# The final layer norm of a transformer step with a mixture of experts: TensorE forms the last tile's sum, VectorE's last residual moves ahead of a centring, and one last store takes the place of two

## What was changed

- The last expert's rows are stored by one scatter of 128 x 1024 once both halves are copied; the list for half rows is gone.
- ScalarE makes two diagonal matrices of the last tile's two gates. `sum_last` on TensorE multiplies the last tile's two rows by them and adds them in PSUM banks 0 and 1, four products in the program, each two instructions. It stands between `gated(2)` and `gated(3)`, and waits until tile 0's centring and squares have left those banks. `weight_rows(4)` on ScalarE and `add_rows(4)` on VectorE are gone, and `gate_rows(4)` reads PSUM.
- VectorE's residual of the last tile stands ahead of the centring of tile 3, not behind it.
- ScalarE's scaling of tile 3 stands behind the last tile's squares and root, not ahead of them.
- The loads of the first norm's gain and shift count on one semaphore, which VectorE waits for once.

```diff
--- before.py
+++ after.py
@@ -195,7 +195,6 @@
         sil = uni[:, 8192:8192 + 3 * DE].rearrange("p (b n) -> p b n", b=3)
         lists = cols[:, 32:32 + 2 * (NE + MORE)].bitcast(i32).rearrange("p (a e) -> p a e", a=2)
         list_s, list_d = lists[:, 0, :], lists[:, 1, :]
-        list_last = cols[:, 84:86].bitcast(i32)
         list_t = cols[:, 86:86 + NE + MORE]
         slot_f = uni[:, 9510:9510 + 2 * NT]
         hgT_hi = act_hi[:, 0:2 * D].rearrange("p (b k t) -> p b k t", b=2, k=KD)
@@ -209,6 +208,7 @@
         fin_v = raw[:, 0, :].rearrange("p (a d) -> p a d", a=4)
         fin_y = uni[:, 0:NT * 2 * D].rearrange("p (n a d) -> p n a d", n=NT, a=2)
         alpha_id = uni[:, 11264:11264 + P]
+        gate_diag = raw[:, 1, 0:2 * P].rearrange("p (c t) -> p c t", c=2)
         nmax = small[:, 68:84].rearrange("p (b n) -> p b n", b=2)
         rsum = small[:, 8:24].rearrange("p (b n) -> p b n", b=2)
         rinv = small[:, 84:100].rearrange("p (b n) -> p b n", b=2)
@@ -318,7 +318,7 @@
         s_zero = sem("zeros_ready")
         s_g0h = sem("first_rows_hi_half_ready")
         s_g0l = sem("first_rows_lo_half_ready")
-        s_x1b = sem("x1_shift_loaded")
+        s_last_sum = sem("gate_diagonals_and_last_sum_ready")
         s_o0 = sem("first_expert_one_hot_ready")
         s_h2t = sem("h2_transposed")
         s_h2c = sem("h2_T_ready")
@@ -369,7 +369,7 @@
         s_aid = sem("alpha_identity_ready")
         s_x1 = sem("x1_ready")
         s_xg = sem("x1_times_gain")
-        s_x1g = sem("x1_gain_loaded")
+        s_x1g = sem("x1_gain_and_shift_loaded")
         s_sq = sem("squares_summed")
         s_fz = sem("final_rows_with_residual")
         s_fu = sem("final_rows_times_gain")
@@ -577,14 +577,14 @@
             sp.dma_start(fin_v[:, 2, :], dap(ins["ln2_g"], 0, [[0, P], [1, D]])).then_inc(s_fv, 16)
             sp.wait_ge(s_hgt, NE - 1)
             sp.dma_start(x1_gain, dap(ins["ln1_g"], 0, [[0, P], [1, D]])).then_inc(s_x1g, 16)
-            sp.dma_start(x1_shift, dap(ins["ln1_b"], 0, [[0, P], [1, D]])).then_inc(s_x1b, 16)
+            sp.dma_start(x1_shift, dap(ins["ln1_b"], 0, [[0, P], [1, D]])).then_inc(s_x1g, 16)
             sp.dma_start(fin_v[:, 3, :], dap(ins["ln2_b"], 0, [[0, P], [1, D]])).then_inc(s_fv, 16)
             sp.wait_ge(s_olo, NE)
             sp.wait_ge(s_slot, 1)
             sp.wait_ge(s_rows_all, 1)
             sp.wait_ge(s_yst[0], 16 * (NE // 2))
             sp.wait_ge(s_yst[1], 16 * (NE // 2 - 1))
-            sp.wait_ge(s_yl, 32)
+            sp.wait_ge(s_yl, 16)
             for n, t in enumerate(T_ORDER):
                 if n == 2:
                     sp.wait_ge(s_xg, NT)
@@ -676,12 +676,10 @@
                 pool.indirect_dma_start(y_dram, bass.IndirectOffsetOnAxis(ap=list_d[:, c:c + 1], axis=0), y_sb[:, c % 2, :], None,
                                         bounds_check=2 * PAGE - 1, oob_is_err=False).then_inc(s_yst[c % 2], 16)
 
-            def store_last(h):
-                pool.wait_ge(s_ya, NE + h)
-                pool.indirect_dma_start(y_dram.rearrange("r (h d) -> (r h) d", h=2),
-                                        bass.IndirectOffsetOnAxis(ap=list_last[:, h:h + 1], axis=0),
-                                        y_sb[:, 1, h * CH:(h + 1) * CH], None,
-                                        bounds_check=4 * PAGE - 1, oob_is_err=False).then_inc(s_yl, 16)
+            def store_last():
+                pool.wait_ge(s_ya, NE + 1)
+                pool.indirect_dma_start(y_dram, bass.IndirectOffsetOnAxis(ap=list_d[:, NE - 1:NE], axis=0), y_sb[:, 1, :], None,
+                                        bounds_check=2 * PAGE - 1, oob_is_err=False).then_inc(s_yl, 16)
 
             for c in range(1, NE + 4):
                 if c < NE:
@@ -691,8 +689,7 @@
                         nc.gpsimd.memset(small[:, 102:103], 0.0).then_inc(s_gi, 1)
                 if 4 <= c < NE + 3:
                     store_rows(c - 4)
-            for h in range(2):
-                store_last(h)
+            store_last()
             more = overflow_chunks(pool)
             with pool.If(more > 0):
                 pool.wait_ge(s_lc, 3)
@@ -1076,7 +1073,7 @@
             with act.If(more > 0):
                 act.wait_ge(s_hot, 2)
                 act.wait_ge(s_lt, 1)
-                act.wait_ge(s_yl, 32)
+                act.wait_ge(s_yl, 16)
                 with act.Fori(0, more) as i:
 
                     e = act.value_load(over_i[0:1, bass.ds(i + 1, 1)], min_val=0, max_val=NE - 1)
@@ -1114,7 +1111,7 @@
             def squares(n):
 
                 act.wait_ge(s_var, NT + n + 1)
-                act.wait_ge(s_fz, n + 1)
+                act.wait_ge(s_fz if n < NT - 1 else s_last_sum, n + 1 if n < NT - 1 else 3)
                 squared = fin_y[:, n, 1, :]
                 if n < NT - 1:
                     z = PS[:, 2 * n:2 * n + 2, :].rearrange("p a n -> p (a n)")
@@ -1133,16 +1130,19 @@
 
             nc.scalar.activation(small[:, 92:93], eps, ACT.Sqrt)
             act.wait_ge(s_slot, 1)
+            act.wait_ge(s_wlo, E0 + NE)
+            act.wait_ge(s_wlp, NE)
+            for c in range(2):
+                a = nc.scalar.activation(gate_diag[:, c, :], ident, ACT.Copy, scale=gates[:, c, NT - 1:NT])
+            a.then_inc(s_last_sum, 1)
             for n in range(3):
                 weight_rows(n)
             for n in range(NT):
-                if n == NT - 1:
-                    scaled_rows(n - 1)
                 squares(n)
                 deviation(n)
-                if n + 3 < NT:
+                if n + 3 < NT - 1:
                     weight_rows(n + 3)
-                if 1 <= n < NT - 1:
+                if n >= 1:
                     scaled_rows(n - 1)
 
 
@@ -1571,8 +1571,6 @@
                 dve.wait_ge(s_g0h, h + 1)
                 V.tensor_tensor(hgT_lo[:, 0, ks, :], PS[:, h, :].rearrange("p (k t) -> p k t", k=4),
                                 hgT_hi[:, 0, ks, :].bitcast(fp32), ALU.subtract).then_inc(s_g0l, 1)
-            for h in range(2):
-                V.tensor_scalar(list_last[:, h:h + 1], PS[:, 7, NE - 1:NE], 2.0, 2.0 * AWAY + h, ALU.mult, ALU.add)
             V.tensor_scalar(list_d[:, 0:NE], PS[:, 7, 0:NE], AWAY, None, ALU.add).then_inc(s_lc, 1)
             dve.wait_ge(s_gi, 1)
             first_wlo_quarter(6).then_inc(s_wlp, 1)
@@ -1713,9 +1711,14 @@
 
             def gate_rows(n):
 
-                dve.wait_ge(s_fs, n + 1)
                 y1 = fin_y[:, n, 0, :]
-                V.tensor_tensor_reduce(out=y1, in0=y1, in1=fin_v[:, cond_of(T_ORDER[n]), :], scale=1.0, scalar=0.0,
+                if n < NT - 1:
+                    dve.wait_ge(s_fs, n + 1)
+                    rows_sum = y1
+                else:
+                    dve.wait_ge(s_last_sum, 2)
+                    rows_sum = PS[:, 0:2, :].rearrange("p a n -> p (a n)")
+                V.tensor_tensor_reduce(out=y1, in0=rows_sum, in1=fin_v[:, cond_of(T_ORDER[n]), :], scale=1.0, scalar=0.0,
                                        op0=ALU.mult, op1=ALU.add, accum_out=moe_sum[:, n:n + 1]).then_inc(s_fm, 1)
 
             def mean(n):
@@ -1730,13 +1733,19 @@
                 V.scalar_tensor_tensor(out=fin_y[:, n, 1, :], in0=z, scalar=neg_mean[:, n:n + 1], in1=fin_v[:, 2, :],
                                        op0=ALU.add, op1=ALU.mult).then_inc(s_fu, 1)
 
+            def last_residual():
+
+                n = NT - 1
+                dve.wait_ge(s_fm, NT)
+                V.scalar_tensor_tensor(out=fin_y[:, n, 1, :], in0=x1[:, T_ORDER[n], :], scalar=ALPHA, in1=fin_y[:, n, 0, :],
+                                       op0=ALU.mult, op1=ALU.add).then_inc(s_last_sum, 1)
+
             def last_tile():
 
                 n = NT - 1
                 b = (NT + n) % 2
                 u, z = fin_y[:, n, 0, :], fin_y[:, n, 1, :]
-                V.scalar_tensor_tensor(out=z, in0=x1[:, T_ORDER[n], :], scalar=ALPHA, in1=u, op0=ALU.mult, op1=ALU.add).then_inc(s_fz, 1)
-                dve.wait_ge(s_fz, NT)
+                dve.wait_ge(s_last_sum, 3)
                 link(V.scalar_tensor_tensor(out=u, in0=z, scalar=neg_mean[:, n:n + 1], in1=fin_v[:, 2, :], op0=ALU.add, op1=ALU.mult))
                 inverse(NT + n)
                 for h in range(2):
@@ -1745,11 +1754,10 @@
                                            op1=ALU.add).then_inc(s_finl, 1)
 
             V.tensor_scalar(alpha_id, ident, ALPHA, None, ALU.mult).then_inc(s_aid, 1)
-            dve.wait_ge(s_x1g, 16)
+            dve.wait_ge(s_x1g, 32)
             dve.wait_ge(s_xn, NT)
             for t in T_ORDER:
                 V.tensor_tensor(x1[:, t, :], x1[:, t, :], x1_gain, ALU.mult).then_inc(s_xg, 1)
-            dve.wait_ge(s_x1b, 16)
             dve.wait_ge(s_xg, NT)
             for n, t in enumerate(T_ORDER):
                 V.tensor_tensor_reduce(out=x1[:, t, :], in0=x1[:, t, :], in1=x1_shift, scale=1.0, scalar=0.0, op0=ALU.add,
@@ -1762,8 +1770,10 @@
                 if n < NT:
```

(21 more changed lines are left out.)

## The program it belongs to

```python
gate = sum(one_hot(ids, N_EXPERTS) * w[..., None], axis=1)     # two experts per token
hid = einsum("nd,edf->nef", t, w_exp_in)
a, up = split(hid, 2, axis=-1)
act = silu(a) * up * gate[:, :, None]
moe = einsum("nef,efd->nd", act, w_exp_out)
...
x = layer_norm(ALPHA * x + gf * moe, ln2_g, ln2_b)             # ALPHA = 2 ** 0.25
```

## Where the time went without the edit

| | us |
|---|---|
| median of 3 runs | 559.44 |
| lowest and highest | 559.08, 561.96 |
| the profiled execution | 560.19 |
| its span | 558.3 |

### Profiler output for the unedited kernel

How to read it: one execution, slowest core, us unless ns; L and a number is a source line. 1 busy time by engine, 2 the same in 40 slices (tenths; PEclk the granted TensorE clock), 3 DMA queues, 4 the chain that set the end, 5 groups by cost and what they waited for, 6 DMA issues and landing times.

```text
span 558.3 us, 8091 instructions
## 1 busy us (share of the span) xinstructions
PE 513.1 (92%) x3141; PEld 422.6 (76%) x3142; DVE 437.1 (78%) x703; ACT 272.8 (49%) x378; POOL 105.2 (19%) x114
## 2 busy tenths in 40 slices
PE   4999999999999997999999999999999999999660
PEld 1579999997799995777787888877888877777220
DVE  3126899989798604997469978879999979887895
ACT  2236602012131315997602216369888787784273
POOL 0005800003000001231000000214534243411311
PEclk9999999999999999999999999999999999999796
DMA  8997996729886631229098029549999999969578
GB/s 297 387 386 227 234 347 195 241 72 274 294 267 207 211 91 39 58 62 261 15 378 287 39 98 365 210 151 321 395 392 387 392 368 373 384 259 320 190 252 173
DMA packets 55743, 138.17 MB, mean 247 GB/s; under 512 B 8311, under 2 KB 17074, under 8 KB 49816
## 3 DMA queue, kind: packets, MB, share of 16 engines
q1 hardware_dynamic: 43704, 114.87, 58.6%
q0 software_dynamic: 9120, 20.80, 12.6%
q10 hardware_dynamic: 2880, 1.98, 1.2%
HBM read 127.61 MB, written 18.10 MB: 261 GB/s over the span
## 4 chain that ended last, share of the span: by engine, by line
PE 47%; DVE 24%; DMA 15%; issue 8%; ACT 5%; SPq 0%; DVEq 0%; POOL 0%; ACTq 0%; POOLq 0%
DMA uni<-in_w_expert_out 11%; PE PS L1877 8%; PE PS L1878 8%; PE PS L1882 8%; PE PS L1779 5%; PE PS L1781 4%; PE PS L1780 4%; DVE act_lo L1525 4%; DVE w_lo L1453 3%; DMA uni<-in_w_ada 2%; DVE PS L1322 2%; PE PS L2274 2%; DVE uni L1338 2%; PE PS L2112 1%; ACT act_hi L991 1%
## 5 line engine op out<-in xcount | busy, mean ns | idle before, releaser
L1779 PE MATMUL PS<-w_hi,act_hi 128*128 128x512 f32 x256 | 103.7, 405 | 1.4 <-DVE act_lo L1546 0.9
L1781 PE MATMUL PS<-w_hi,act_lo 128*128 128x512 f32 x256 | 100.1, 391 | 0.0
L1780 PE MATMUL PS<-w_lo,act_hi 128*128 128x512 f32 x256 | 99.9, 390 | 0.0
L1877 PE MATMUL PS<-act_hi,w_hi 128*128 128x320 f32 x320 | 97.4, 313 | 0.2 <-issue 0.2
L1878 PE MATMUL PS<-act_lo,w_hi 128*128 128x320 f32 x320 | 96.4, 309 | 0.0
L1212 DVE SCALAR_TENSOR_TENSOR uni<-raw,uni 128x512 f32<-128x512 f32 x112 | 75.1, 743 | 0.0
L1882 PE MATMUL PS<-act_hi,w_lo 128*128 128x320 f32 x320 | 72.9, 309 | 0.0
L1453 DVE TENSOR_TENSOR w_lo<-raw,w_hi 128x2048 fp32r<-128x2048 f32 x28 | 64.0, 2285 | 0.8 <-ACT w_hi L981 0.6
L1877 PEld LDWEIGHTS PS<-act_hi,w_hi 128*128 128x128 f32 x320 | 60.1, 188 | 4.0 <-issue 3.2
L1878 PEld LDWEIGHTS PS<-act_lo,w_hi 128*128 128x128 f32 x320 | 60.1, 188 | 0.0
L1779 PEld LDWEIGHTS PS<-w_hi,act_hi 128*128 128x128 f32 x256 | 48.2, 188 | 13.4 <-issue 3.1
(11 more groups left out here) (273 smaller groups left out, 871.2 us busy)
## 6 DMA issues: line engine op xcount, KB each, us to landing
raw<-in_w_expert_in SPq DMA_DIRECT2D x28, 1024.0 KB, 13.1
raw<-in_w_ada SPq DMA_DIRECT2D x20, 1024.0 KB, 6.9
uni<-in_w_expert_out SPq DMA_DIRECT2D x16, 1024.0 KB, 12.5
raw<-in_w_in SPq DMA_DIRECT2D x12, 1024.0 KB, 7.3
uni<-expert_rows SPq DMA_DIRECT2D x10, 512.0 KB, 7.7
uni<-in_w_ada SPq DMA_DIRECT2D x4, 1024.0 KB, 14.5
raw<-in_w_out SPq DMA_DIRECT2D x4, 1024.0 KB, 6.6
w_lo_before_subtraction<-in_w_expert_in SPq DMA_DIRECT2D x4, 1024.0 KB, 7.6
```

The source lines that it names most:

```text
L1779: T.matmul(out, lh, rh, start=first, stop=False)
L1780: T.matmul(out, lh, rl, start=False, stop=False)
L1781: return T.matmul(out, ll, rh, start=False, stop=last)
L1877: T.matmul(out, a, h_hi[:, k, sl], start=f, stop=False)
```

## Forecast, written ahead of the run

At the end VectorE, ScalarE and TensorE share one chain; tile 3's store lands about 0.4 us later than the last one did. Sum: 0.3 us slower, up to 1 us with contention; 559.7 us, range 558.5 to 560.9.

## On the chip

The edit cost 0.52% of the run time.

| | before | changed |
|---|---|---|
| median, us | 559.08 (21 runs) | 561.43 (21 runs) |
| lowest and highest | 555.72, 561.96 | 559.16, 565.17 |
| ratio to before | | 1.0052, 95% interval 1.0035 to 1.0069 |
| the profiled execution, and its span | 560.19, 558.3 | 563.49, 561.7 |

A forecast was written before the change was run, and what follows sets the result against it.

The forecast's parts named there:

- the slack given to GpSimd's store: At the end: tile 3's store had landed 1.2 us ahead of the last one; now about 0.4 later than that did.
- the delay itself: Tile 3's store, behind the last deviation, starts near 551.1 instead of 549.44, 1.65 us later.
- 0.43 us an instruction: TensorE ahead of tile 3's product: starts lie 0.43 us apart, four instructions take 1.98 us, eight about 3.4.
- contention of up to 1 us: Tile 3's store shares the queues with the last tile's 512 KB: up to 1 us slower in all, instead of 0.3.
- The eight TensorE instructions: Ahead of tile 3's product: about 3.4 us from near 540.3; that product ends near 545.6 instead of 544.48.
- the scaling's new place: Tile 3's scaling on ScalarE stands behind the last deviation, so its store starts 1.65 us later.
- the first product: TensorE's first product stays at 532.35, behind its own residual products, though the row loads start about 1.5 us earlier.
- VectorE's saved addition: From the fourth tile on VectorE loses a 1.28 us addition; centring tile 2 and gating tile 4 move up by it.
- The last tile's own chain: Last squares start near 548.35 instead of 549.18; the last tile's store goes 0.7 to 0.85 us earlier.
- The other side: Earlier rows start every product sooner, the whole 1.5 us reaches the end: about 558.0 us; faster had chance 0.05.

The follow-up runs named there:

- the later halves: The kernel before with one more VectorE instruction of 1.28 us, output unread, right ahead of the two last halves: 559.58 us beside 558.9, ratio 0.9995 (0.9976 to 1.0015).

## Afterwards

### Why the prediction was wrong

The prediction was 559.7 us, within 558.5 and 560.9, with 0.91 for a change within 0.5%. Measured were 561.43 us and a ratio of 1.0052 (1.0035 to 1.0069), 2.9 us slower.

**The main cause.** GpSimd's last store, that of tile 3, starts later, and the end of the program hangs on that store. In the changed kernel it started 16.87 us after tile 0's centring instead of 13.35. Two moves of the change put it back: tile 3's scaling stands behind the last root on ScalarE, and TensorE's eight instructions for the last tile's sum stand ahead of tile 3's product, which started 9.23 us after tile 0's centring instead of 6.41. With nothing changed but the place of the scaling, the kernel before became 0.40% slower (0.23 to 0.56), 2.2 us, with the last tile's own stores as early as ever (15.74 us after tile 0's centring, 15.73 without). With only TensorE's part taken out of it, ScalarE and VectorE forming the last tile's sum again, the changed kernel was no longer measurably slower than the kernel before (ratio 1.0006, 0.9987 to 1.0026). In all eight traces GpSimd's drain ended 2.8 to 2.9 us after that store had landed, and the span 0.2 us later.

**The step that failed: the slack given to GpSimd's store.** The prediction saw that the store would go back, put the delay at 1.65 us, and set 1.2 us of it against the last tile's landing, since SyncE waited 1.2 us longer for that one. The wait is real, but SyncE's isn't the last queue. Before the change GpSimd drained from its last store on for 8.70 us, until 558.13 of a span of 558.3, when SyncE had been through since 556.8. By the profiles the store had no slack: the end kept its distance of about 3 us to the landing of this store in all eight, wherever the last tile's stores landed. What would have told it is the wait of SyncE's queue at the closing barrier, 1.5 us, and the drain rows of each queue. (The prediction's own terms, 1.65 less 1.2, give 0.4 us where its sum says 0.3; that isn't what failed.)

**The term that was mis-sized: the delay itself.** It came to 2.51 us by the trace's clock, or 3.5 from tile 0's centring, where 1.65 was predicted. The prediction took TensorE's products at 0.43 us an instruction throughout. In the profile tile 2's product took 3.48 us instead of 1.98: tile 1's product had followed tile 0's at once, TensorE had then been idle for 2.6 us, and the clock stood at 1.2 GHz. The earlier rows don't bring this about each time: in two other profiles of kernels with the one store TensorE was through with its residual products sooner (8.5 and 8.6 us for 9.6), and tile 1's product came after 1.2 to 1.5 us of idle. The new instructions began near 541 instead of 540.3, tile 3's product began at 544.31, and ScalarE, which had 2.9 us of waiting, then had two squares, two roots and two scalings in a row ahead of the store. The store also took 0.8 us longer to drain (9.51 us for 8.70), which the prediction had named as contention of up to 1 us. With TensorE kept busy by products with zeros the clock stayed at 2.4 GHz and the store came 1.45 us earlier in the profile, but the kernel was not measurably faster (1.0050, 1.0027 to 1.0073), so the clock isn't shown to be a cause of the measured loss; its share is open. The changed kernel's 6 runs with a mean granted clock of 0.983 or more took 560.0 us on average, its 15 others 562.7.

**What was right, and one more miss.** The eight TensorE instructions held the queue for 3.4 us (540.88 to 544.31), as was said; the scaling's new place delays the store; and the first product didn't come earlier for the earlier rows. VectorE's saved addition should have moved tile 2's centring up by 1.28 us. Measured from tile 0's centring it stood at 7.82 us, before at 7.86, and only with the zero products at 6.67. The last tile's own chain should have been 0.7 to 0.85 us earlier, and in the changed kernel it wasn't: its root started 15.2 us after tile 0's centring, before the change 14.4, and 13.1 only with TensorE's part left out. The gain of the reordering was eaten by TensorE's queue. The two belong together: without TensorE's part the changed kernel measured 559.72 us beside 558.9 (ratio 1.0006, 0.9987 to 1.0026), with only the scaling put back 1.0022 (1.0004 to 1.0041). Against the 1.0052, timed apart, the first takes away about 2.6 us of the 2.9, the second about 1.7; they overlap, since the scaling waits on the last root, and the root on ScalarE's work for tile 3's late product.

**The other side.** The way to a gain was priced at 1.5 us from the earlier rows. The row loads came 0.9 us earlier, measured from the last expert's last product, and 0.5 to 0.6 us in the four other kernels with the one store. The merged store alone did make the kernel before 0.20% faster (0.02 to 0.38), 1.1 us, where the prediction had nothing for it. It was outweighed. Where those 1.1 us enter is open.

**Why the store can't just change queues.** It adds to the shift that stands in the output. The Trainium skill, DMA: Bandwidth & Descriptors, "SWDGE vs HWDGE vs iDMA", says that accumulation during a DMA is to be had from GpSimd only; every such store here was issued there, and no run tried another.

### What to carry to other kernels

Find the queue that closes the program before giving any store slack: look at each engine's drain rows and the wait at the closing barrier, not only at the landings that one queue waits for. When work is put ahead in an in-order queue, follow what it pushes back, a product here, through the next engine's queue down to the last store. Where one engine's last transfer sets the end, order the work for that transfer, even if the last tile's own arithmetic gets later: with tile 3's scaling put back, the last squares came 1.9 us later and that store 0.6 us earlier, and the changed kernel lost 1.2 us instead of 2.9.

### What the runs showed of the hardware

- After its last accumulating store of 512 KB GpSimd's drain took 8.6 to 10.2 us, and it ended 2.8 to 2.9 us after SyncE saw the store landed. SyncE's drain took 7 ns.
- That store landed 5.8 to 6.2 us after its start in six profiles, and 6.7 and 7.4 us after in the two where the last tile's two stores were issued 0.1 us ahead of it. In a third, where they were issued 0.25 us ahead, it took 6.2, so that these stores slow it down isn't shown. The Trainium skill, DMA: Bandwidth & Descriptors, "Anatomy of one DMA — SWDGE (gpsimd) path", fits 2.0 us plus the bytes over 436 GB/s, which by that page gives an estimate of 3.2 us for 512 KB; the accumulating stores here took 5.1 to 7.4.
- The last tile's two stores, issued 3.6 us behind GpSimd's instead of 2.4, took 3.3 us to land instead of 4.1 in one pair of profiles: of 1.2 us of lateness 0.4 was left at their landing.
- Idle of 2.6 us before tile 2's product came with a granted clock of 0.50 to 0.55 in three kernels. Idle of 2.0 to 2.1 us left it at 1.0 in the kernel before and in the one with only the scaling moved, but with the later halves and with the scaling put back the product behind 1.96 us of idle took 2.90 and 2.61 us. So kernels that are alike up to this place (the one before, the one with only the scaling moved, the one with the later halves) didn't keep the same clock at it.
